# Delta-rule heads: decay rows spread by DMA instead of TensorE, and the next head's projection steps dealt out anew

## The edit

Each head's two rows of G go to DRAM once, in the gate stage ahead of the heads, and come back before each head by one DMA that spreads them over all 128 partitions of E. The four spreading matmuls and `select_G` are gone; VectorE forms the arguments in place in E. The 64 steps of the next head's projections are placed anew: five go between the token transposes of the 128-row tiles and those of the last tile, steps 5 to 21 ahead of the key and query transposes (before: 0 to 15), 22 to 25 behind them (16, 17), 26 to 36 behind the key products (18 to 25), and the six levels keep 13 steps (before: 24). The steps between the tiles of the state walk stay. ScalarE takes projections 3 and 4 earlier.

```diff
@@ odd_gates, SyncE
                 first.start(sp)
+                sp.wait_ge(*rows_ready.done(0, 0))
+                sp.dma_start(M["G_rows"], rows_g[:].rearrange("h i t -> h (i t)")).then_inc(g_stored.sem, 16)
                 first.finish(sp)
+                sp.wait_ge(*g_stored.done(0, 15))
@@ gdn_heads
-    GB = (7, 4)
+    LEVEL_FILL = (39, 40, 42, 43, 44, 45, 46, 47, 48, 49, 50, 51, 52)
...
-        def select_G(dve, h):
-
-            if h is None:
-                return
-            dve.wait_ge(*s["G_psum"].before(h, 0))
-            dve.tensor_scalar(gsel, M["grow"][:], M["const"][0:H, bass.ds(h + M.at["diag8"][0], 1)], None, ALU.mult
-                              ).then_inc(s["gsel_ready"].sem, 1)
-
@@ pe_turn
             for t in range(PT):
                 turn_tokens(t)
+            project(pe, ahead, 0, 5)
             pe.wait_ge(*s["gT_copied"].done(h - 1, T - 2))
             pe.sem_inc(M.passed, 1)
             turn_tokens(PT)
...
-            pe.wait_ge(*s["gsel_ready"].done(h, 0))
             pe.wait_ge(*s["tok_copied"].done(h, 1))
-            pe.matmul(PS[GB[1]][:, 0:SEQ], M.c("ones", H), gsel[:, 1, 0:SEQ], start=True, stop=True)
             pe.wait_ge(*s["gT_copied"].before(h, 0))
-            pe.matmul(PS[GB[0]][:, 0:SEQ], M.c("ones", H), gsel[:, 0, 0:SEQ], start=True, stop=True)
-            for i in range(2):
-                last = pe.matmul(PS[6][:, i * DEC:(i + 1) * DEC], M.c("ones", H), gsel[:, i, SEQ:TOK], start=True, stop=True)
-            last.then_inc(s["G_psum"].sem, 1)
-            project(pe, ahead, 0, 16)
+            project(pe, ahead, 5, 22)
             pe.wait_ge(*s["tok_copied"].done(h, T - 1))
             pe.wait_ge(*s["kq_norm"].done(h, 0))
...
             last.then_inc(s["kq_psum"].sem, 1)
-            project(pe, ahead, 16, 18)
+            project(pe, ahead, 22, 26)
...
             last.then_inc(s["kk_psum"].sem, 1)
-            project(pe, ahead, 18, 26)
+            project(pe, ahead, 26, 37)
...
             last.then_inc(s["X1_psum"].sem, 1)
-            project(pe, ahead, 26, 28)
+            project(pe, ahead, 37, 39)
...
-                project(pe, ahead, *((28 + 5 * n, 30 + 5 * n) if n < 4 else (40 + 2 * n, 41 + 2 * n)))
+                project(pe, ahead, LEVEL_FILL[2 * n], LEVEL_FILL[2 * n + 1])
...
-                project(pe, ahead, *((30 + 5 * n, 33 + 5 * n) if n < 4 else (41 + 2 * n, 42 + 2 * n)))
+                project(pe, ahead, LEVEL_FILL[2 * n + 1], LEVEL_FILL[2 * n + 2])
@@ act_turn
             take_projection(act, ahead, 2)
+            take_projection(act, ahead, 3)
...
                 if n == 0:
-                    take_projection(act, ahead, 3)
                     high(act, ahead, 3)
+                elif n == 1:
+                    take_projection(act, ahead, 4)
                 elif n == 2:
                     tanh_conv(act, ahead, 0)
-                    take_projection(act, ahead, 4)
@@ dve_turn
-            dve.wait_ge(*s["G_psum"].done(h, 0))
-            dve.wait_ge(*s["attn_ready"].before(h, 0))
+            dve.wait_ge(*s["G_loaded"].done(h, 15))
...
-                    src = PS[GB[i]][0:R, t * P:t * P + R] if t < PT else PS[6][0:R, i * DEC:(i + 1) * DEC]
-                    last = dve.scalar_tensor_tensor(E[0:R, i, t * P:t * P + R], src, M["Gcol"][0:R, t, bass.ds(h, 1)],
+                    at = E[0:R, i, t * P:t * P + R]
+                    last = dve.scalar_tensor_tensor(at, at, M["Gcol"][0:R, t, bass.ds(h, 1)],
                                                     M.c(name, R)[:, 0:R], ALU.subtract, ALU.add)
...
-                    select_G(dve, ahead)
@@ SyncE of gdn_heads
+                def load_G(h):
+                    sp.wait_ge(*s["attn_ready"].before(h, 0))
+                    sp.dma_start(E[:].rearrange("p i t -> p (i t)"), M["G_rows"][bass.ds(h, 1), :].broadcast_to([P, 2 * TOK])
+                                 ).then_inc(s["G_loaded"].sem, 16)
...
                 with sp.Fori(1, H) as h:
                     for ct in range(4):
                         sp.wait_ge(*s["w_split_low"].done(h - 1, ct))
                         load(h, ct)
+                    load_G(h - 1)
                 sp.wait_ge(*s["w_split_low"].done(H - 1, 3))
+                load_G(H - 1)
```

More of the change, by code:

```diff
@@ L1099, in odd_gates @@
         cachep, cachec = sig("cache_psum"), sig("cache_copied")
-        x_kept = sig("x_kept", 32)
+        x_kept, g_stored = sig("x_kept", 32), sig("G_rows_stored", 16)
         split = SplitInput(ph, M)
@@ L1241, in gdn_heads @@
         E = sb("E", [P, 2, TOK])
-        gsel = E[0:H]
         AT, atT = sb("AT", [P, TOK]), sb("attnT", [P, TOK])
@@ L1257, in gdn_heads @@
         names = {"w_loaded0": 16, "w_loaded1": 16, "w_loaded2": 16, "w_loaded3": 16, "state_loaded": 16, "prompt_stored": 16,
-                 "sample_stored": 16, "gsel_ready": 1, "G_psum": 1, "arg_ready": 1, "E_ready": 2, "proj_psum": 8, "proj_copied": 8,
+                 "sample_stored": 16, "G_loaded": 16, "arg_ready": 1, "E_ready": 2, "proj_psum": 8, "proj_copied": 8,
                  "cache_put": 1, "conv_step": 9, "conv_ready": 3, "tanh_conv": 3, "silu_ready": 3, "cache_saved": 1, "tanh_z": 1,
@@ L1797, in _ @@
                 dve.memset(pj[:, :, 0:3], 0.0).then_inc(cleared.sem, 1)
-                select_G(dve, 0)
                 low(dve, 0, 0)
@@ L2082, in build @@
         M["modT"], M["gate"] = sb("modT", [P, 2, 16, 2]), sb("gate", [2, 2, D])
+        M["G_rows"] = nc.dram_tensor("G_rows", [GDN_H, 2 * TOK], F32, kind="Internal").ap()
         M["ps"] = [ctx.enter_context(nc.psum_tensor(f"bank{i}", [P, 512], F32)) for i in range(8)]
```

## The computation

```python
qkv = conv(concat(buf0, h @ w_in))          # four taps, then silu
q, k = l2norm(q) * D_DK ** -0.5, l2norm(k)
G = jnp.cumsum(_to_chunks(g, cs), axis=-1)
gam = jnp.exp(jnp.where(causal, G[..., :, None] - G[..., None, :], -jnp.inf))
a_mat = jnp.where(strict, jnp.einsum('nbhtd,nbhsd->nbhts', kb, kc) * gam, 0.0)
sol = lax.linalg.triangular_solve(a_mat + eye, rhs, left_side=True, lower=True, unit_diagonal=True)
attn = jnp.einsum('nbhtd,nbhsd->nbhts', qc, kc) * gam
# then, block by block: u = u0 - w S; o = qg S + attn u; S = g_last S + kg^T u
```

## The kernel as it stood

| | before |
|---|---|
| time, median of 3 runs | 1967.97 us (1965.27 to 1968.25) |
| the profiled execution | 1968.12 us, span 1966.3 us |
| mean granted TensorE clock | 0.934 |
| busy: TensorE, VectorE, ScalarE, GpSimd | 88%, 46%, 31%, 11% |
| TensorE busy from 1356 to 1427 us (71 us) | 67.63 us |
| granted clock in that stretch | 0.98 |

### Its profile

How to read it: one execution, slowest core, us unless ns; L and a number is a source line. 1 busy time by engine, 2 the same in 40 slices (tenths; PEclk the granted TensorE clock), 3 DMA queues, 4 the chain that set the end, 5 groups by cost and what they waited for, 6 DMA issues and landing times. The chain is left out here.

```text
span 1966.3 us, 32407 instructions
## 1 busy us (share of the span) xinstructions
PE 1733.2 (88%) x11392; PEld 1505.2 (77%) x11392; DVE 913.5 (46%) x2012; ACT 614.8 (31%) x1523; POOL 222.2 (11%) x481
## 2 busy tenths in 40 slices
PE   6876999999699999899369998899999999987797
PEld 1125888888599999699268888788888788776696
DVE  0044344353355554522555544566666656653422
ACT  0033232322222322423444432323333433432422
POOL 0010000000000000000100000033233223222000
PEclk9986999999799999799679999899999999998798
DMA  6642241322223321141232112211101101000322
GB/s 253 232 135 69 55 113 49 75 57 66 58 69 78 97 53 53 33 134 43 73 89 73 51 31 68 59 33 45 37 23 35 36 24 33 4 25 1 96 86 70
DMA packets 193344, 133.40 MB, mean 68 GB/s; under 512 B 13174, under 2 KB 188210, under 8 KB 191094
## 3 DMA queue, kind: packets, MB, share of 16 engines
q1 hardware_dynamic: 178296, 123.00, 22.0%
q10 hardware_dynamic: 14976, 9.45, 1.6%
HBM read 121.34 MB, written 11.09 MB: 67 GB/s over the span
## 5 line engine op out<-in xcount | busy, mean ns | idle before, releaser
L160 PE MATMUL bank<-hT_low,gdn_w_high 128*128 128x288 f32 x512 | 170.6, 333 | 8.0 <-DVE gdn_w_low L1333 8.0
L161 PE MATMUL bank<-hT_high,gdn_w_low 128*128 128x288 f32 x512 | 155.6, 304 | 0.0
L162 PE MATMUL bank<-hT_high,gdn_w_high 128*128 128x288 f32 x512 | 155.4, 304 | 0.0
L160 PE MATMUL bank<-output_gT_low,output_w_high 128*128 128x288 f32 x512 | 154.3, 301 | 0.0
L161 PE MATMUL bank<-output_gT_high,output_w_low 128*128 128x288 f32 x512 | 152.7, 298 | 0.0
L162 PE MATMUL bank<-output_gT_high,output_w_high 128*128 128x288 f32 x512 | 152.7, 298 | 0.0
L1725 POOL TENSOR_TENSOR gdn_A_level<-gdn_AT,const 128x128 f32<-128x128 f32 (+1 forms) x232 | 104.3, 482 | 181.7 <-PE bank L1486 95.3
L160 PEld LDWEIGHTS bank<-hT_low,gdn_w_high 128*128 128x128 f32 x512 | 100.5, 196 | 15.9 <-DVE gdn_w_low L1333 8.1
L161 PEld LDWEIGHTS bank<-hT_high,gdn_w_low 128*128 128x128 f32 x512 | 100.9, 197 | 0.0
L162 PEld LDWEIGHTS bank<-hT_high,gdn_w_high 128*128 128x128 f32 x512 | 100.5, 196 | 0.0
L160 PEld LDWEIGHTS bank<-output_gT_low,output_w_high 128*128 128x128 f32 x512 | 98.1, 192 | 3.2 <-issue 3.2
(11 more groups left out here) (451 smaller groups left out, 4687.8 us busy)
## 6 DMA issues: line engine op xcount, KB each, us to landing
x<-in_w_in_even SPq DMA_DIRECT2D x72, 512.0 KB, 4.2
x<-in_w_in_odd SPq DMA_DIRECT2D x56, 512.0 KB, 4.1
setup_w_ada<-in_w_ada SPq DMA_DIRECT2D x16, 1536.0 KB, 6.6
output_w_out<-in_w_out_even SPq DMA_DIRECT2D x28, 256.0 KB, 3.5
output_w_out<-in_w_out_odd SPq DMA_DIRECT2D x28, 256.0 KB, 3.5
x<-in_x_prompt SPq DMA_DIRECT2D x2, 2048.0 KB, 9.4
out_y_p<-x SPq DMA_DIRECT2D x1, 2048.0 KB, 6.8
x<-out_y_p SPq DMA_DIRECT2D x1, 2048.0 KB, 11.0
```

Of the source, the lines that this page charges most:

```text
L160: pe.matmul(out, w[0], x[1], start=first, stop=False)
L161: pe.matmul(out, w[1], x[0], start=False, stop=False)
L162: return pe.matmul(out, w[0], x[0], start=False, stop=last)
```

## Expected

TensorE was taken to bound the heads. Per head, 1.5 us saved against a 1.6 us clock drop and 0.2 us of new waits gave near +0.3 us, at most +2 us over seven: 1968 us, range 1957 to 1980.

## Timing with the edit

The edit hardly moved the run time (+0.18%).

| | before | after |
|---|---|---|
| median of 20 runs each | 1968.32 us | 1971.43 us |
| ratio, 95% interval | | 1.0018 (1.0010 to 1.0026) |
| the profiled execution: time, span | 1968.12, 1966.3 us | 1974.02, 1972.3 us |
| TensorE busy, whole span | 1733.2 us | 1716.7 us |
| mean granted clock | 0.934 | 0.935 |

A forecast was written before the change was run, and what follows sets the result against it.

The forecast's parts named there:

- The spreading matmuls are 2.3 us of TensorE a head and their removal is a gain.: In each head, the change removes the matmuls that spread G's rows, 2.3 us of TensorE.
- The early five delay everything behind the last token tile by 0.9 us.: Before the last token transposes: five steps (2.0 us) in a 1.14 us gap delay these and all that follows by 0.9 us.
- TensorE idles about 4 us in front of step 16.: Ahead of the key and query transposes: TensorE arrives near 1413.5, step 16 starts near 1417.5; about 4 us idle.
- The clock drops behind that idle, 1.6 us.: Behind the idle before step 16: a clock drop like the one seen before, set as a loss of 1.6 us.
- The short waits behind the transposes get filled.: Behind the key and query transposes: waits of 0.4 and 0.7 us should be filled.
- The levels lose 0.2 us.: In the levels, which have fewer steps: some 0.2 us of new waits.
- The sum, +0.3 us a head.: Over a whole head: 1.5 us saved against 1.6 and 0.2 us lost, near +0.3 us, called no change.
- 1.2 us of loss (1.6 for the clock less 0.4): Up to the key transposes: clock drop 1.6 us, against 0.4 us saved by starting them at 1419.9 with six more steps done.
- 0.9 us of gain (1.1 less 0.2): Behind the key transposes: waits of 0.4 and 0.7 us filled, against some 0.2 us of new waits in the levels.

## Review

### Why the prediction was right, and what it had not seen

**The outcome.** The forecast was 1968 us, no change within 0.2%, range 1957 to 1980; measured were 1971.43 us and a ratio of 1.0018 (1.0010 to 1.0026): inside the range and just inside the 0.2%, on the slow side of it.

**The main cause.** The change is two changes that cancel. Spreading the decay rows by DMA is worth 0.8%: alone, with the projection steps where they were, it took 1952.9 us. On top of it, the new places of the steps cost as much again: in a middle head TensorE is busy 2.0 us less (67.61 to 65.57) and waits 2.5 us more (3.83 to 6.34). Waits of 1.14, 0.41 and 0.67 us are gone, one of 0.49 us and above all one of 4.23 us have come. The costliest piece is the five steps put between the token transposes: added alone to the kernel with the DMA spread, they brought it from 1952.9 to 1972.1 us; taken alone out of the whole change, they brought it from 1971.4 to 1962.3 us. Six steps ahead of the key and query transposes do harm as well, but only where the five are absent (1947.4 to 1962.3 us); with the five in place, moving the six back gave nothing (1972.3 us).

**How five steps in an idle gap cost time.** The gap in front of the last token tile was 1.14 us, the five steps take 2.0 us, so the last tokens are turned 0.85 us later after the head's first transposes. Behind them hangs a chain that TensorE has no part in: copies on ScalarE, sums on VectorE, means and roots on GpSimd, scales and norms on VectorE, and the low half of the next weight tile. All of it came later: the low half began 12.21 us after the first transposes instead of 11.32. TensorE got nothing to do in exchange, since the steps used early are missing later: it stood still for 4.23 us in front of step 16, once in every head. The steps are a fixed supply of cover; they were spent where 1.1 us was open and missed where 4.2 us was.

**The clock.** After that wait the matmuls ran 0.24 us apart instead of 0.13, at 1.2 instead of 2.4 GHz, for 3.4 us. This is not what sets the changed kernel apart from the kernel before, which had a stretch of the same length in its first projection steps (1410.0 to 1413.4): the granted clock of the head is 0.98 in both. There it cost about 1.6 us as well: in the seventh head of its trace, where the clock did not fall, the key transposes began 12.13 us after the head's first transposes, in the heads two to six 13.6 to 13.8. It is what sets both apart from the fastest kernel. Take the kernels with the DMA spread, 13 steps in the levels and steps 16 to 25 behind the transposes, one without and one with the five early steps. Both do the same ten transposes and ten steps up to the key products; without the five this takes from 11.72 to 17.37 us after the head's first transposes, with them from 12.44 to 20.59. So the products start 3.22 us later: 0.72 because the inputs are late, and 2.50 because the same work runs 8.15 instead of 5.65 us, 5.7 us of it at half rate. The head periods differ by the same amount, 71.70 against 68.49 us. The Trainium skill ("TensorE: Matmul & The Clock Gate", section "What's actually happening") says that the throttled state is the default and that activity releases it; the trace agrees: the spacing is 0.13 us ahead of the wait, 0.24 behind it, and 0.13 again further on.

**Point by point.**

- *The spreading matmuls are 2.3 us of TensorE a head and their removal is a gain.* Right in the main: the DMA spread alone gave 16 us of the kernel. Heads two to six of its trace are 1.3 to 1.9 us shorter than the same heads before, so not all of the 16 us is seen there.
- *The early five delay everything behind the last token tile by 0.9 us.* Right: 0.85 us for the tile, 0.89 us for the low half.
- *TensorE idles about 4 us in front of step 16.* Right: 4.23 us. With TensorE still spreading the rows, under the new dealing, the wait was 2.44 us, step 16 started at nearly the same place (13.40 against 13.56 us after the first transposes) and the time was 1970.8 us: what TensorE was spared had turned into waiting. The Trainium skill (the same page, "Step-by-step: what each phase is for") states that matmuls stay in program order. The trace agrees: the normed queries, the later input of the key and query transposes, were ready at 1417.70, and these transposes began at 1422.98, directly behind step 21.
- *The clock drops behind that idle, 1.6 us.* Right: the six steps took 4.0 us (1418.97 to 1422.98) instead of 2.4. The sum counts this stretch in full and does not take off the one that the kernel before had ahead of the transposes. That was right too: the first steps now ran 0.13 us apart, but step 16 waits for VectorE, so what they gained turned into waiting.
- *The short waits behind the transposes get filled.* Right: no such wait is left in the changed kernel.
- *The levels lose 0.2 us.* Not contradicted: no wait stands in the levels in the changed kernel's list. The same move of eleven steps is seen best between two kernels with the DMA spread and no early steps, in heads at a granted clock of 1.00: the waits fell from 5.53 to 4.50 us and the head from 69.44 to 68.49, so 0.08 us of 1.03 was lost.
- *The sum, +0.3 us a head.* Measured were +0.47 in the traced head (0.5 to 0.6 over the heads two to six) and 3.1 us over the kernel, which is 0.44 for each of seven. Both parts of the sum came out. Up to the key transposes it has 1.2 us of loss (1.6 for the clock less 0.4); measured were 1.43, the transposes 3.83 us later in the head with six more steps of 0.40 us done. Behind them it has 0.9 us of gain (1.1 less 0.2); measured were 0.96. So the number is not luck in these heads. That it lies within 0.2% was close: the interval of the ratio goes to 1.0026.

**What the prediction had not seen.** It treated the two placements as one loss with two parts that add, and gave more words to the six steps. Moving the six back behind the transposes should, by its sums, have gained the 1.2 us that the low half takes. The wait did shrink from 4.23 to 3.11 us, but the clock then stayed halved for 5.7 us behind the wait instead of 3.4, and the kernel took 1972.3 us. A wait shorter by a quarter was worth nothing; taking the five early steps out as well, which left single waits of at most 1.3 us and a granted clock of 1.00 in most heads, was worth 25 us (1947.4 us).

**What stays open.** From the first head's first transposes to the last head's, the profiled changed kernel takes 8.8 us longer than the kernel before, while the medians differ by 3.1. The first head has 4.3 us of this and the seventh 1.8, and in the trace of the kernel before the clock fell in neither of the two; how often other executions have that was not counted. A rival to the account was not tried: in the traces of the kernel before, of the changed kernel, of the new dealing alone and of the changed kernel with the six steps moved back, the falls of the clock come 71.68 us apart, and the middle heads take about 71.4, 71.9, 71.7 and 71.7 us with different work in them. Whether the loop is held near that length by the clock, so that kernels with a fall in every head come out alike whatever is done in them, no run shows. The gain from losing the falls altogether (68.49 us a head) does not depend on it.

### What to carry to other kernels

Filler work on an in-order engine belongs in the longest wait that it can cover, and it must not stand ahead of an instruction that starts a long chain on other engines: before a gap is filled, ask whether what ends the gap is on the way to the next wait. A filler step has inputs of its own; one whose inputs are made behind the inputs of the instruction that it precedes turns into a barrier. When a change that removes 2 us of work from a busy engine moves nothing, test its halves alone: here one was worth -0.8%, and the other, which alone changed nothing (1.0007), gave all of it back on top of the first.

### What the runs showed of the hardware

- In heads two to six of all kernels traced, a wait of TensorE of 2.0 to 4.2 us had matmuls at half rate at its end or within 2 us behind it. Shorter waits, 1.1 to 1.5 us and then 0.7, were followed by them in some heads and not in others: with the DMA spread alone the granted clock was 1.00 and 0.98 in turn over these heads, and with 13 steps in the levels as well it was 1.00 in five heads running. In two heads of the changed kernel without the five early steps, half rate came behind these short waits, and the later wait was then under 0.5 us instead of 2.0.
- Half rate is cheap where a wait follows: with the DMA spread alone a head with the lowered clock took 69.73 us and one without 69.44 us. The fall there lies in steps ahead of the key and query transposes, which without it are done 0.9 us before the transposes' inputs are ready. Behind the wait, as in the changed kernel, six steps alone lost 1.6 us.
- A shorter wait did not mean a shorter stretch at half rate: 3.4 us behind one of 4.23 us, 5.7 us behind one of 3.11 us. With the DMA spread and the five early steps alone, two heads running had the same wait of 3.1 us, with 3.4 us at half rate in one (71.22 us) and 5.8 behind the wait in the next (72.05 us).
- The DMA that spreads two rows of 576 numbers over 128 partitions took 4.9 us from issue to landing (median of eight); VectorE never waited for it, and forming the arguments from SBUF took as long as from PSUM (2.56 against 2.53 us for the ten instructions).
